# Hybrid decoder step: the last tile's probabilities transposed by a transposing DMA of SyncE instead of TensorE and a ScalarE copy

**Profile.** One profiled execution on the slowest core, in us unless ns is written; L12 is line 12 of the kernel. 1 busy time (PEld: TensorE's weight loads), 2 busy tenths in 40 slices (PEclk: granted clock), 3 DMA queues, 4 the chain that ended last, 5 costly groups with the idle time before them and its releaser, 6 DMA issues.

```text
span 818.1 us, 14968 instructions; the slowest of 8 cores (813.7 to 818.1 us)
## 1 busy us (share of the span) xinstructions
PE 731.5 (89%) x4661; PEld 367.0 (45%) x4746; DVE 456.2 (56%) x915; ACT 369.1 (45%) x666; POOL 194.5 (24%) x376
## 2 busy tenths in 40 slices
PE   1966399988989899999898999999889999999994
PEld 1433245545435454555454555544444444444441
DVE  3698752759356464466475563485565654633333
ACT  5487644483636452365555352455734433210102
POOL 3071711233254241214162031113030010100001
PEclk9996589999899999999999999999999999999998
DMA  8996132784877998299766675465733334845542
GB/s 237 321 233 153 51 108 40 127 177 69 204 138 167 179 199 166 71 242 255 168 143 166 158 190 133 124 216 173 190 97 117 109 95 141 260 137 164 153 116 103
DMA packets 61341, 128.63 MB, mean 157 GB/s; under 512 B 7648, under 2 KB 10880, under 8 KB 61104
## 3 DMA queue, kind: packets, MB, share of 16 engines
q1 hardware_dynamic: 46432, 101.84, 40.8%
q0 software_dynamic: 14832, 25.83, 21.9%
HBM read 127.48 MB, written 28.12 MB: 190 GB/s over the span
## 4 chain that ended last, share of the span: by engine, by line
PE 70%; issue 7%; DVE 7%; ACT 6%; DMA 6%; POOL 2%; SPq 1%; DVEq 0%; POOLq 0%; ACTq 0%
PE FB L581 31%; PE FB L610 14%; PE MB L441 7%; PE MB L550 6%; DMA wf_scr<-WF 3%; PE FB L441 2%; DMA RES<-w_in 2%; ACT P L815 1%; DVE XC L990 1%; PE MB L433 1%; PE FB L599 1%; PE MB L520 1%; ACT L804 1%; DVE MB L1022 1%; PE MB L561 1%
## 5 line engine op out<-in xcount | busy, mean ns | idle before, releaser
L581 PE MATMUL FB<-XT,WF 128*128 128x512 bf16 x1369 | 317.5, 380 | 3.1 <-issue 0.6
L581 PEld LDWEIGHTS FB<-XT,WF 128*128 128x128 bf16 x1408 | 134.5, 98 | 159.3 <-issue 7.4
L610 PE MATMUL FB<-WF,FFT 128*128 128x512 bf16 x638 | 152.1, 384 | 3.5 <-DVE RES L1085 2.1
L847 ACT ACTIVATE TH<-FB 128x512 f32<-128x512 f32 x88 | 52.6, 598 | 167.8 <-PE FB L581 167.4
L1076 DVE SCALAR_TENSOR_TENSOR TH<-TH,FB 128x512 f32<-128x512 f32 x88 | 60.3, 685 | 119.9 <-PE FB L581 119.0
L1290 POOL DMA_DIRECT2D WF<-w_ffn x102 | 59.0, 581 | 195.9 <-PE MB L561 55.0
L610 PEld LDWEIGHTS FB<-WF,FFT 128*128 128x128 bf16 x660 | 62.2, 99 | 73.8 <-issue 8.6
L441 PE MATMUL MB<-XT,WIN 128*128 128x512 bf16 x317 | 76.7, 384 | 0.6
L1085 DVE TENSOR_TENSOR RES<-FB,RES 128x512 f32<-128x512 f32 x64 | 42.2, 690 | 60.0 <-PE FB L610 48.4
L1215 POOL TENSOR_SCALAR SM<-SM 128x1 f32<-128x1 f32 (+1 forms) x68 | 15.9, 234 | 233.7 <-ACT JUNK L740 221.4
L1078 DVE SCALAR_TENSOR_TENSOR FFT<-FB,TH 128x512 bf16<-128x512 f32 x88 | 60.9, 692 | 9.4
(11 more groups left out here) (250 smaller groups left out, 886.5 us busy)
## 6 DMA issues: line engine op xcount, KB each, us to landing
WF<-wf_scr SPq DMA_DIRECT2D x162, 256.0 KB, 3.0
WF<-w_ffn POOLq DMA_DIRECT2D x94, 256.0 KB, 6.5
wf_scr<-WF SPq DMA_DIRECT2D x64, 256.0 KB, 6.8
RES<-xp SPq DMA_DIRECT2D x16, 512.0 KB, 8.2
y_p<-RES SPq DMA_DIRECT2D x16, 512.0 KB, 4.7
RES<-w_in SPq DMA_DIRECT2D x14, 512.0 KB, 7.4
XSTG<-xp SPq DMA_DIRECT2D x9, 512.0 KB, 8.2
RES<-w_out SPq DMA_DIRECT2D x8, 512.0 KB, 5.6
```

The lines of the kernel that those rows point to most:

```text
L581: ins = e.matmul(FB[ib][:, :], w, XT2[:, c, :], start=(c == 0), stop=(c == 7))
L610: ins = e.matmul(FB[s][:, :], FFT[:, fl * 512 + s * 128:fl * 512 + (s + 1) * 128], w, start=(fl == 0), stop=(fl == HF - 1))
L847: e.activation(TH[:, f % 2, :], FB[2 * fl % 4][:, :], AF.Tanh, scale=0.5).then_inc(*done("th", t, f))
```

**Timings so far.**

| | us |
|---|---|
| median of three runs | 823.15 |
| lowest and highest run | 820.73, 872.99 |
| span of the profiled execution, slowest core (core 4) | 818.1 |
| spans of the eight cores | 813.7 to 818.1 |
| busy in the span: TensorE, VectorE, ScalarE, GpSimd | 731.5, 456.2, 369.1, 194.5 |

**Reference program.**

```python
def _sink_attention(q, k, v, mask, sinks):
    s = jnp.einsum('bnqkgd,bnskd->bnkgqs', q, k) * (HEAD_DIM ** -0.5)
    s = jnp.where(mask[None, :, None, None], s, -jnp.inf)
    p = jax.nn.softmax(jnp.concatenate([s, sink], axis=-1), axis=-1)[..., :-1]
    o = jnp.einsum('bnkgqs,bnskd->bnqkgd', p, v)
...
def _layer(...):
    xn = _rmsnorm(x, norm1_g)
    xr, gr, q, k, v = jnp.split(xn @ w_in, IN_SPLITS, axis=-1)
    rec = rglru(conv(xr)) * gelu(gr)
    att = _prompt_attention(q, k, v, attn_sinks)   # 128-token blocks, each sees itself and the one before
    mix = jnp.concatenate([_rmsnorm(rec), _rmsnorm(att)], axis=-1)
    h = x + mix @ w_out
    hn = _rmsnorm(h, norm2_g)
    y = h + (silu(hn @ w_gate) * (hn @ w_up)) @ w_down
```

**Change tried.** For the last tile (u = 3) alone, stage k = 3 of the attention runs on SyncE: one transposing DMA from P[m % 2] to PTS[m % 2] for each of the eight steps. TensorE's eight transposes and ScalarE's copy are gone for this tile. The values step (k = 5) and the output step (k = 6) stand at slots start + 7 and start + 8 instead of start + 5 and start + 6.

```diff
-STAGE_AT = {}
+ATT_AT = (0, 1, 2, 3, 4, 7, 8)
...
-        plan.append((start, STAGE_AT.get((t, name), range(stages)), name, args))
+        plan.append((start, ATT_AT if name == "att" and args[0] == 3 else range(stages), name, args))
...
+    def p_read(u, m):
+        return (f"l_pt{m % 2}" if u == 3 else "p_t"), u, m
+    def pt_held(u, m):
+        return (f"l_pt{m % 2}" if u == 3 else "pts_a" if u else "pts"), u, m
...
-            if k == 3:
+            if k == 3 and u < 3:
                 pe.wait_ge(*after("exp", u, m, 3))
                 ps = bf(take(("pt", u, m), "pts_a" if u else "pts", u, m))
...
-                pe.wait_ge(*after("pts_a" if u else "pts", u, m))
+                pe.wait_ge(*after(*pt_held(u, m)))
...
-                    act.wait_ge(*after("p_t", u, m - 2))
+                    act.wait_ge(*after(*p_read(u, m - 2)))
...
-            if k == 4 and u:
+            if k == 4 and 0 < u < 3:
                 act.wait_ge(*after("p_t", u, m))
...
+        def att(k, u, m):
+            if k == 3 and u == 3:
+                sp.wait_ge(*after("exp", u, m, 3))
+                sp.wait_ge(*(after("pv", u, m - 2) if m >= 2 else after("pv", u - 1, m + 6)))
+                e.dma_start_transpose(out=PTS[m % 2][:, :].rearrange("p (b q) -> p b q", b=8), in_=P[m % 2][:, :]).then_inc(*landed(f"l_pt{m % 2}", u, m))
```

More of the change, by code:

```diff
@@ L810, in att @@
                 if m >= 2:
-                    act.wait_ge(*after("p_t", u, m - 2))
+                    act.wait_ge(*after(*p_read(u, m - 2)))
                 elif u:
-                    act.wait_ge(*after("p_t", u - 1, m + 6))
+                    act.wait_ge(*after(*p_read(u - 1, m + 6)))
                 for hc in range(4):
@@ L1428, in sp_program @@
             load_w(n)
-        walk(e, {"winc": winc, "woutc": woutc, "lead": lead, "copies": copies, "smp": smp, "norm": norm, "xres": xres, "xstg": xstg, "kv": kv, "wout": wout, "ffn": ffn})
+        walk(e, {"winc": winc, "woutc": woutc, "lead": lead, "copies": copies, "smp": smp, "norm": norm, "xres": xres, "xstg": xstg, "kv": kv, "att": att, "wout": wout, "ffn": ffn})
         for s in range(4):
```

**Outcome.** Run time stayed within half a per cent, down by 0.42%.

The changed kernel takes 0.9958 of the time before, 95% interval 0.9938 to 0.9977: 3.5 us less, between 1.9 and 5.1. Forecast were 5.0 us. The medians of all 13 runs each are 820.50 and 823.16 us. Every ratio here compares fast executions alone, since both kernels also have slower ones in which the cores of a die show a lower granted clock; the profiled executions of `e2_before_copies_late` and `e9_copies_split` were of that kind.

A forecast was written before the change was run, and what follows sets the result against it. TensorE, almost gapless from 585 us and before that waiting on a ScalarE, GpSimd and VectorE chain, was taken as the bound; 3.3 + 1.76 = 5.0 us off the 823.15 median gave 818.2 us, range 813.5 to 832.

The forecast's parts named there:

- the sum: Gain over the last tile's attention: 3.3 us up to 613.34 plus 1.76 from four later groups, 5.0 us.
- D: Transposing DMA's time from issue to landing: bounded by 2.7 and 12.0 us, taken as 5, 9.6 for m = 2.
- The cover: Time from last exponential to the values step's new place: 8.4 us for m = 6, 10.4 for m = 2.
- the lead at my points: Gain so far on TensorE's timeline: 3.2 us at 585, 1.95 at 601.23, 3.3 at 613.34, 5.0 in all.
- the group at 603.95: Eight TensorE transposes run at a lower rate after an idle stretch; removing them gains 0.85 us.
- The banks: First stretch: 1.24 us TR wait mostly goes, 0.1 returning one unit later; 0.89 us exponentials wait becomes a similar one.
- The output steps: On VectorE: m = 0's moves behind the scan, convolution 1.0 us earlier; another delays the adds, wait 2.07 to about 3.
- Rival 1: Transposing DMA's blocks land one after the other in 12 us; values steps wait 11.2 us, net + 6.2, 829.4 us; chance 0.15.
- Rival 3: First stretch gives nothing and the output step before the adds costs 1.0; gain 2.1 us, 821.0 us; chance 0.15.
- the first stretch: Last tile's attention up to 585 us, where TensorE waits four times on a ScalarE, GpSimd, VectorE chain; gain 3.2 us.
- rival 2: Transposing DMA takes 16 us or holds SyncE's queue; waits add to 39, net + 34, 857 us; chance 0.09.
- SyncE's queue: Each DMA stands some 1 to 3 us for exponentials; weight loads' 21 us lead hides it, copies slip about 2 us.

The follow-up runs named there:

- e2_before_copies_late: The kernel before with only the three cache copies moved from slot 20 to slot 56 of the same tile; ratio 1.0028 (1.0011 to 1.0044).
- e9_copies_split: The changed kernel with the two cache copies cut into eight pieces of up to 256 KB, spread over the fourth tile's walk; ratio 0.9967 (0.9946 to 0.9988).
- e1_copies_late: The changed kernel with the three cache copies issued in slot 56 of the same tile instead of slot 20; ratio 0.9946 (0.9930 to 0.9962).
- e4_dma_old_slots: The changed kernel with values and output steps back at start + 5 and start + 6, copies still in slot 20; ratio 0.9997 (0.9972 to 1.0022).
- e5_copies_t3: The changed kernel with the three cache copies in slot 36 of the fourth tile's walk; ratio 1.0007 (0.9995 to 1.0019).
- e3_slots_only: The kernel before, transposes and ScalarE's copies kept, last tile's values and output steps two slots later; ratio 0.9980 (0.9945 to 1.0015).
- e7_copies_t3_m2_late: e5_copies_t3 with the output step of m = 2 one slot later (start + 9); ratio 0.9984 (0.9953 to 1.0016).

**Why the prediction was right or wrong.**

- **The size.** 5.0 us forecast, 3.5 measured (1.9 to 5.1). The forecast lies just inside the interval. The number owes something to luck: the sum holds two errors of opposite sign, a transpose that was late, and a gain at full clock that was priced too low.
- **Below the sum: the transpose of m = 2.** "With D = 5 (9.6 for m = 2) nothing waits, and the cost is nothing" is the step that failed. Its landing beside the copies was 8.2 to 13.4 us, and TensorE waited up to 4.4 for it. Both sides of the comparison were off. The cover was 9.2 us on core 6, not 10.4. And the 9.6 was made from the middle value of the plain loads beside the copies, while the slowest of them in the same window of the kernel before took 11.8 us:

```profile
L1330 SPq DMA_DIRECT2D WF<-wf_scr x7: 319/320/1776, 571.4 to 587.7; - x7
...
DMA to landing us min/median/max: 3.1/5.6/11.8
```

The issue of a plain load is held there too, but for 1.8 us at most, this one for 6.5. `e1_copies_late` shows that the late landing goes with the copies, `e4_dma_old_slots` that less cover makes the wait longer.
- **What the late transpose cost the kernel.** Less than its wait. About 3 us of waiting stand at this place on every core, for the transpose or for the adds. On core 6 the rest of the wait is 1.4 us of the 3.9 lost and the clock 2.5. Runs without the late transpose are not shown to be faster: `e1_copies_late` is at 0.9946, `e9_copies_split`, with no wait for any DMA, at 0.9967. So the late transpose does not explain by itself why 6.0 us of stretch became 3.5 us of time. The clock behind the longer wait for the adds is a second part, and what lies ahead of the stretch an open one.
- **Above the sum: the clean gain.** At full clock it is 6.0 us, against 5.0. I take core 1 before (clock held) and core 4 after, laid together at the second projection of the recurrence ahead of the attention: the lead at my points is 3.4 us where I had 3.2, 2.2 at the end of the adds' wait (1.95), 3.3 behind the group at 603.95 (2.8), 3.9 at the next feed-forward unit (3.3) and 6.0 behind the attention (5.0). The missing 0.5 at 603.95 is a wait of 0.51 us for the exponentials ahead of that group, which core 1 has and core 4 does not, which I put down to core 4's lower clock covering it. The last four groups brought 2.1 instead of 1.76: small gaps around each go as well.
- **Clock.** I priced the group at 603.95 at the lower rate and did not ask whether the lower rate would stay. It stayed on some cores and went on others, worth 0.9 us of stretch in the kernel before and 1.6 and more after. The forecast itself had the wait for the adds grow to about 3 us, and gave the clock behind it no price: with the queue free it fell on three cores of eight in `e1_copies_late`, six in `e5_copies_t3` and seven in `e9_copies_split`, for 1.3 to 2.8 us of stretch where nothing else differs.
- **The banks.** Right in that the 1.24 us wait for TR went. The 0.89 us wait for the exponentials became one of 1.79 (I had called it similar, it is 0.9 longer), with 0.58 for FFT behind it, which the sum did not have. `e3_slots_only` shows the TR wait staying as long as the transposes take their bank.
- **The output steps.** Right on both counts: the convolution came 0.9 us earlier (1.0 forecast), and the wait for the adds grows to 3.1 us where no late transpose comes before it ("about 3"). `e7_copies_t3_m2_late` shows the 1.0 us alone.
- **D itself.** Bounded by 2.7 and 12.0, taken as 5, measured 3.2 to 3.6 in the median of every core of the changed kernel, and up to 5.7 for a step beside no copy. Rival 1 falls. Rival 3 falls with the lead of 3.4 us at the end of the first stretch. Of rival 2 one step of eight shows the hold of the queue, and none a landing of 16 us. The figure from the Trainium skill ("VectorE: DVE Perf Modes", section "The three transpose paths"), 1309 ns for one block, must not be multiplied by the blocks: as an estimate, eight would take 10.5 us by it. The trace does not bear this out; it shows 3.0 us for all eight in one transfer.
- **SyncE's queue.** I gave it no price beyond waiting. An issue takes 1.25 us, about four times the 0.32 of a plain load, and up to 7.1 behind the copies. The weight loads' lead did hide this: TensorE waited for none of them in the changed kernel's stretch.

**What to carry to other kernels.**

A transfer that comes between two engine steps has to be covered for its worst landing, not its middle one, so look for what stands ahead of it in its queue before looking at how long it takes. Large copies that nobody waits for are not free: beside them weight loads took up to 16.1 us to land in slot 20 and 16.8 in the fourth tile, and the lead of some 21 us hid the first, that of 13.8 not the second. In pieces of up to 256 KB, three slots apart, they made nothing wait. Removing a wait of TensorE can leave a longer one elsewhere, and the clock behind it is part of the price. And when an instruction group leaves an engine, check which memory bank the following steps get and what short work lands in front of the step that gates the busiest engine; here these two were waits of 1.2 and 1.0 us, as long as five groups of transposes.

**What the runs showed of the hardware that I had not expected.**

- A transposing DMA of 128x1024 bf16, SBUF to SBUF, lands in 3.0 us, close to the 2.7 us of a plain load of the same bytes. Its issue takes 1.25 us on SyncE's queue; that of a plain load takes 0.32.
- It moves in small packets. The page counts 69788 packets after against 61341 before, 16096 of them under 512 bytes against 7648: 8448 more in eight transfers, 1056 each for 1024 rows of 256 bytes.
- Behind two copies of 1016 KB its issue itself takes 6.5 us on core 6 and 7.1 on core 1, though on cores 3 and 4 only 1.3 and 1.7. Why it is held there is not settled; that it goes with the copies is shown by `e1_copies_late`.
- The same idle time does not give the same clock on every core. Behind a wait of 3.1 us, in `e1_copies_late`, cores 1 and 7 show a granted clock of 0.81 in the next 15 us, core 3 0.89 and the others 1.00.
